# Final RMSNorm of the second-to-last tile, run subtile by subtile inside that tile's own iteration

## The chip, the cores and the metric

One Trainium2 chip runs the program on 8 cores. Each core works on its own tokens and never talks to another. The time is the device time of the slowest core, in microseconds (us). "PE" is TensorE (matrix multiply), "ACT" ScalarE, "DVE" VectorE, "POOL" GpSimd, "SP" the engine that issues the stores.

## What is computed

One layer of an encoder trunk and a final norm. Each core has 2048 prompt tokens and 32 sample tokens of width 1024. The first two stages (gated convolution with pooling, then a feed-forward block) are untouched here. The third stage and the final norm are:

```python
x = x + (p @ w_ple) * sigmoid(rms(x, g_ple) @ w_ple_gate)
y = x * rsqrt(mean(x * x) + 1e-6) * g_final
```

## The kernel before

The residual x stays in SBUF for the whole program, one slot of 128 tokens by 1024 per subtile (`xr`). Stage three loops over five tiles: p0 to p3 with 512 tokens (four subtiles s0 to s3 of 128 rows) and `smp` with 32 tokens (one subtile of 32 rows). A subtile is worked in two halves of 512 columns, so a prompt tile has eight groups, g0 to g7, and `smp` has two. Group g of `ple_main` is a fixed chain:

- PE: 2 matmuls (L775, p @ w_ple) into one PSUM bank, 8 matmuls (L779, the gate) into another. There are three banks of each kind, so PE can be at most three groups ahead of the engines that empty them.
- ACT: the sigmoid, L783 (called **sig** below).
- DVE: the product of the sigmoid and the first bank, L785 (**m**).
- POOL: the product added into `xr`, L788 (**a**).

The final norm of a tile (`final_steps`) is, per subtile, a square with a running sum on ACT, L802 (**sq**); then for the tile as a whole two tiny instructions on POOL, L807 (scale and epsilon) and L809 (**pow**, to the power -0.5), on 128 rows by 4 columns; then per subtile a scaling on DVE, L815 (**y**), into one of four output buffers, and its store from SP, L823 (`smp`: L820). Its inputs are the finished sums in `xr`, so it lags by one tile: while tile i is worked, the final norm of tile i - 1 is put between tile i's groups, its four sq ahead of g0 to g3, its pow behind g3, its y behind g4 to g7. The norm of p3 is thus put between the two groups of `smp`, and that of `smp` behind everything.

Between the groups g4 to g7 the next tile's normalized input is also transposed on PE and copied out on ACT (L288). Behind g7 stands `ple_pre` of the next tile: PE transposes its p (L752) and ACT copies that out (L756); the first matmul of the next tile reads that copy.

Nothing reorders the work: each engine gets its instructions in the order in which the Python program issues them, and each instruction carries waits on counters of the engines whose results it needs. Where a step stands in that program is therefore its place in the queue of its engine.

Of the kernel before, what the change touches and what calls it, by code (L numbers as in the profile page):

```python
# [7 lines left out]
AF = mybir.ActivationFunctionType  # L8
ALU = mybir.AluOpType

NCORES = 8
D = 1024
# [7 lines left out]
EPS = 1e-6  # L20
# [166 lines left out]
def build_program():  # L187
# [5 lines left out]
    def dout(name, shape):  # L193
        return nc.dram_tensor(name, list(shape), F32, kind="ExternalOutput").ap()
# [10 lines left out]
    y_p = dout("y_p", (NPT, D)); y_s = dout("y_s", (NSAMP, D))  # L205
# [6 lines left out]
    pg = Prog(nc)  # L212
# [18 lines left out]
    NSTAT = 8  # L231
# [9 lines left out]
    def xkey(slot):  # L241
        return ("x", slot)

    statflip = [0]
# [29 lines left out]
    def nstage_b_steps(tile, hb, hT, hTkey, tbanks, hbk="hb"):  # L274
        name, ntok, nsub, rows, xs0 = tile
        steps = []
        for cg in range(4):
            def step(cg=cg):
                bank = tbanks[cg % 2]
                tv = ps_bf(bank)  # L280
                fns = []
                for s in range(nsub):
                    for c in (2 * cg, 2 * cg + 1):
                        fns.append(lambda e, s=s, c=c, tv=tv: e.transpose(out=tv[:, c % 2, s * 128: s * 128 + rows],  # L284
                                                                          in_=hb[:rows, s, c * 128:(c + 1) * 128],
                                                                          identity=identb[:rows, :rows]))
                pg.op("pe", fns, reads=[(hbk, s) for s in range(nsub)] + [("const",)], writes=[("ps", bank)])
                pg.op("act", lambda e, tv=tv: e.activation(out=hT[:, 2 * cg:2 * cg + 2, 0:ntok], in_=tv[:, :, 0:ntok], func=AF.Copy),  # L288
                      reads=[("ps", bank)], writes=[hTkey])
            steps.append(step)  # L290
        return steps
# [77 lines left out]
    for gg in (3, 2, 1, 0):  # L369
        pg.dma("pool", lambda e, gg=gg: e.dma_start(out=win[:, :, 512 * gg:512 * (gg + 1)],  # L370
                                                    in_=w_in[:, 512 * gg:512 * (gg + 1)].rearrange("(k p) n -> p k n", p=128)),
               writes=[("win", gg)])
    pg.dma("sp", lambda e: e.dma_start(out=xr[:, 0:4, :], in_=xp[0:TS, :].rearrange("(s p) d -> p s d", p=128)),
           writes=[xkey(s) for s in range(4)])
# [178 lines left out]
    def get_n(k):  # L553
        if k not in nsteps:
            st = nst3_a_steps(k, MAIN[k]); n = MAIN[k][2]
            nsteps[k] = (st[:n], st[n], st[n + 1:])
        return nsteps[k]
# [4 lines left out]
    for kk in range(2):  # L562
        pg.dma("pool", lambda e, kk=kk: e.dma_start(out=wout[:, 4 * kk:4 * kk + 4, :],
                                                    in_=w_out[512 * kk:512 * (kk + 1), :].rearrange("(k p) n -> p k n", p=128)),
               writes=[("wout", kk)])
# [3 lines left out]
    for t in (1, 2):  # L569
        pg.dma("sp", lambda e, t=t: e.dma_start(out=xr[:, 4 * t:4 * t + 4, :],  # L570
                                                in_=xp[TS * t:TS * (t + 1), :].rearrange("(s p) d -> p s d", p=128)),
               writes=[xkey(4 * t + s) for s in range(4)], after=[halo_done])
    pg.dma("sp", lambda e: e.dma_start(out=xr[0:NSAMP, 16, :], in_=xs[:, :]), writes=[xkey(16)], after=[halo_done])
    pg.dma("sp", lambda e: e.dma_start(out=xr[:, 12:16, :], in_=xp[TS * 3:TS * 4, :].rearrange("(s p) d -> p s d", p=128)),
           writes=[xkey(12 + s) for s in range(4)])
# [16 lines left out]
    for i, tile in enumerate(MAIN):  # L592
# [13 lines left out]
        pre_g, post_g, tail = {}, {}, []  # L606
# [25 lines left out]
    if STOP_AFTER_PHASE >= 2:  # L632
# [61 lines left out]
        for j in range(NB):  # L694
            if j == 2:
                for kk in range(2):
                    pg.dma("pool", lambda e, kk=kk: e.dma_start(out=wgate[:, 4 * kk:4 * kk + 4, :],
                                                                in_=w_gate[512 * kk:512 * (kk + 1), :].rearrange("(k p) n -> p k n", p=128)),
                           writes=[("wgate", kk)])
# [28 lines left out]
    if STOP_AFTER_PHASE >= 3:  # L728
# [3 lines left out]
        def load_p(i, tile):  # L732
            name, ntok, nsub, rows, xs0 = tile
            if name == "smp":
                pg.dma("pool", lambda e: e.dma_start(out=pb[0:NSAMP, i % 2, 0, :], in_=psm[:, :]), writes=[("pb", i % 2)])
            else:
                t = int(name[1:])
                pg.dma("pool", lambda e, t=t: e.dma_start(out=pb[:, i % 2, :, :],
                                                          in_=pp[TS * t:TS * (t + 1), :].rearrange("(s p) n -> p s n", p=128)),
                       writes=[("pb", i % 2)])  # L740
# [3 lines left out]
        yrot = [0]; srot = [0]  # L744
# [50 lines left out]
        def final_steps(i, tile):  # L795
# [29 lines left out]
                steps.append(lambda s=s: ystep(s))  # L825
            return steps

        def merge(a, b):
            out = []
            for j in range(max(len(a), len(b))):  # L830
                if j < len(a):
                    out.append(a[j])
                if j < len(b):
                    out.append(b[j])
            return out

        nT = len(MAIN)
# [3 lines left out]
        def get_f(k):  # L841
            if k not in fsteps:
                st = final_steps(k, MAIN[k]); n = NSUB[k]
                fsteps[k] = (st[:n], st[n], st[n + 1:])
            return fsteps[k]

        def run(steps):
            for st in steps:
                st()
# [3 lines left out]
        for i, tile in enumerate(MAIN):  # L853
            if i + 1 < nT:
                load_p(i + 1, MAIN[i + 1])
            bg_act, bg_dve, pows = [], [], []
            post_g = {}
            ngrp = 2 * tile[2]
            nF = 0
            if i >= 1:  # L860
                sq, pwF, yF = get_f(i - 1); bg_act += sq; nF = len(sq)
            if i + 2 < nT:
                sq, pw, _ = get_n(i + 2); bg_act += sq; pows.append(pw)
            if i >= 1 and i + 1 < nT:
                bg_dve += get_n(i + 1)[2]
            tail = []
            if i >= 1:
                pa = -(-len(bg_act) // ngrp)
                gF = (nF - 1) // pa
                post_g.setdefault(gF, []).append(pwF)  # L870
                for q, st in enumerate(yF):
                    if gF + 1 + q < ngrp:
                        post_g.setdefault(gF + 1 + q, []).append(st)
                    else:
                        tail.append(st)
            if i + 1 < nT:
                k1 = (i + 1) % 2
                tsteps = nstage_b_steps(MAIN[i + 1], hb3[:, k1, :, :], hT3[:, k1, :, :], ("hT3", k1), (0, 1), hbk="hb2_%d" % k1)
                for q, st in enumerate(tsteps):
                    post_g.setdefault(min(ngrp - 1, max(0, ngrp - 4) + q), []).append(st)  # L880
            ple_main(i, tile, bg_act, bg_dve, post_g)
            for pw in pows:
                pw()
            run(tail)
            if i + 1 < nT:
                ple_pre(i + 1, MAIN[i + 1])
# [4 lines left out]
    if STOP_AFTER_PHASE < 3:  # L891
        for t in range(4):
            pg.dma("sp", lambda e, t=t: e.dma_start(out=y_p[TS * t:TS * (t + 1), :].rearrange("(s p) d -> p s d", p=128),
                                                    in_=xr[:, 4 * t:4 * t + 4, :]),
                   reads=[xkey(4 * t + s) for s in range(4)], store=True)
# [57 lines left out]
```

How the kernel before makes its waits and increments, by code:

```python
            def body(e):  # L156
                for waits, fns, inc in self.ops[engname]:
                    for sid, val in waits:
                        e.wait_ge(so[sid], val)
                    last = None
                    for f in fns:
                        last = f(e)
                    if inc is not None and last is not None:
                        last.then_inc(so[inc[0]], inc[1])
```

## Time and profile before

| what | us |
|---|---|
| two timed runs | 913.83 and 939.86 (median 926.85) |
| the profiled execution, its own time | 914.2 |
| its span, first to last instruction, slowest core (core 7) | 912.6 |
| the other cores' spans | 906.6 to 911.5 |
| PE busy in that span | 786.0 (86%) |
| POOL, ACT, DVE busy | 198.8, 266.7, 487.7 |

The profile shows one execution on core 7. The span is 1.6 us shorter than the time of the same execution. Stage three of core 7 lies from about 803 us to the end: p0 from 803.0, p1 from 827.3, p2 from 848.9, p3 from 872.2, `smp` from 893.3. Times in the rows count from the start of the span.

### The profile page before, as it was taken

What the parts mean: (1) busy time and instruction counts of PE and PEld (TensorE: products, weight loads), DVE (VectorE), ACT (ScalarE), POOL (GpSimd) and SP (SyncE); (2) the same over time, 40 slices, a digit from 0 to 9 for tenths busy, and PEclk for the clock granted to TensorE, in tenths of its full rate; (3) what the DMA queues carried; (4) which work ended last, traced back from release to release, by engine and by line L of the source; (5) the groups of instructions that cost most, each with busy time, mean ns of one, the idle gap of its engine ahead of it and who ended that gap; (6) DMA issues with size and microseconds to landing.
All of it is one profiled execution on the core that took longest, in us unless ns stands there. A gap on an engine that the chain in (4) does not pass through costs nothing.

```text
span 912.6 us, 12675 instructions; the slowest of 8 cores (906.6 to 912.6 us)
## 1 busy us (share of the span) xinstructions
PE 786.0 (86%) x4199; PEld 364.7 (40%) x4199; DVE 487.7 (53%) x687; ACT 266.7 (29%) x472; POOL 198.8 (22%) x214
## 2 busy tenths in 40 slices
PE   0349898989886789999999999999999998789993
PEld 0213343434343344444444444444444443334441
DVE  0218364552635275566556565565655657615755
ACT  1421413222242553111221112212121133157653
POOL 2218181633521100100000000000000000027865
PEclk9979899999986989999999999999999999989997
DMA  8998000000001050472303214032050000111324
GB/s 178 175 240 185 1 1 1 1 1 24 1 2 26 8 86 23 57 129 39 55 0 47 46 17 78 0 47 48 1 92 2 1 0 1 24 24 15 102 94 190
DMA packets 27237, 47.04 MB, mean 52 GB/s; under 512 B 1651, under 2 KB 16035, under 8 KB 27174
## 3 DMA queue, kind: packets, MB, share of 16 engines
q0 software_dynamic: 21776, 26.89, 20.0%
q1 hardware_dynamic: 5398, 19.35, 6.2%
q8 instruction: 35, 0.57, 0.2%
q14 instruction: 28, 0.23, 0.1%
HBM read 64.53 MB, written 8.59 MB: 80 GB/s over the span
## 4 chain that ended last, share of the span: by engine, by line
PE 74%; DVE 8%; DMA 6%; ACT 5%; issue 4%; POOL 1%; DVEq 0%; ACTq 0%; POOLq 0%; SPq 0%
PE ps L672 26%; PE ps L656 23%; PE ps L393 8%; PE ps L499 8%; PE ps L779 6%; DMA arena<-w_in 3%; DVE arena L456 2%; DVE arena L264 2%; DMA arena<-xp 2%; ACT arena L288 2%; PE ps L775 2%; PE ps L284 1%; DVE arena L447 1%; ACT arena L253 1%; DVE arena L462 1%
## 5 line engine op out<-in xcount | busy, mean ns | idle before, releaser
L672 PE MATMUL ps<-arena 128*128 128x512 bf16 (+1 forms) x1088 | 246.5, 384 | 5.5 <-DVE arena L677 5.3
L656 PE MATMUL ps<-arena 128*128 128x512 bf16 (+1 forms) x1280 | 238.1, 341 | 4.1 <-ACT arena L288 2.9
L677 DVE TENSOR_TENSOR arena<-arena,ps 128x512 f32<-128x512 f32 (+1 forms) x272 | 184.7, 686 | 47.0 <-PE ps L672 35.2
L661 ACT ACTIVATE arena<-ps 128x512 f32<-128x512 f32 (+1 forms) x160 | 82.6, 517 | 366.5 <-PE ps L656 342.5
L663 DVE TENSOR_TENSOR arena<-arena 128x512 bf16<-128x512 f32 (+1 forms) x160 | 93.5, 592 | 142.7 <-ACT arena L661 142.4
L656 PEld LDWEIGHTS ps<-arena 128*128 128x128 bf16 x1280 | 108.3, 98 | 130.9 <-issue 12.2
L672 PEld LDWEIGHTS ps<-arena 128*128 128x128 bf16 (+1 forms) x1088 | 105.6, 99 | 137.4 <-issue 21.2
L393 PE MATMUL ps<-arena 128*128 128x512 bf16 (+2 forms) x736 | 123.5, 324 | 38.7 <-ACT arena L421 22.4
L264 DVE SCALAR_TENSOR_TENSOR arena<-arena 128x1024 bf16<-128x1024 f32 (+2 forms) x52 | 66.3, 1323 | 72.0 <-POOL arena L260 68.5
L393 PEld LDWEIGHTS ps<-arena 128*128 128x128 bf16 x736 | 56.9, 100 | 104.0 <-issue 49.0
L499 PE MATMUL ps<-arena 128*128 128x512 bf16 (+1 forms) x272 | 70.7, 420 | 5.5 <-ACT arena L471 5.5
L288 ACT ACTIVATE arena<-ps 128x1024 bf16<-128x1024 bf16 (+2 forms) x64 | 52.5, 821 | 61.5 <-PE ps L284 59.8
L779 PE MATMUL ps<-arena 128*128 128x512 bf16 (+1 forms) x272 | 69.1, 400 | 0.0
L788 POOL TENSOR_TENSOR arena<-arena 128x512 f32<-128x512 f32 (+1 forms) x34 | 56.0, 1654 | 38.1 <-DVE arena L785 37.1
L253 ACT ACTIVATE arena<-arena 128x1024 bf16<-128x1024 f32 (+2 forms) x52 | 54.7, 1053 | 31.1 <-DMA arena<-xp 20.7
L409 POOL TENSOR_TENSOR arena<-arena 128x512 f32<-128x512 f32 (+7 forms) x50 | 53.8, 1076 | 35.4 <-ACT arena L421 30.4
L258 POOL TENSOR_SCALAR arena<-arena 128x4 f32<-128x4 f32 (+2 forms) x16 | 3.1, 191 | 252.4 <-ACT arena L253 237.8
L643 POOL DMA_DIRECT2D arena<-w_up x7 | 6.3, 904 | 228.7 <-PE ps L656 228.7
L503 DVE TENSOR_TENSOR arena<-arena,ps 128x512 f32<-128x512 f32 (+1 forms) x34 | 23.3, 687 | 59.4 <-PE ps L499 54.9
L284 PE MATMUL ps<-arena 128*128 128x128 bf16 (+2 forms) x416 | 35.3, 233 | 22.1 <-DVE arena L264 10.0
L785 DVE TENSOR_TENSOR arena<-ps,arena 128x512 f32<-128x512 f32 (+1 forms) x34 | 23.4, 687 | 40.7 <-ACT arena L783 27.1
L499 PEld LDWEIGHTS ps<-arena 128*128 128x128 bf16 (+1 forms) x272 | 27.9, 106 | 42.1 <-issue 19.1
(62 smaller groups left out, 374.6 us busy)
## 6 DMA issues: line engine op xcount, KB each, us to landing
arena<-xp SPq DMA_DIRECT2D x4, 2048.0 KB, 25.8
arena<-w_up POOLq DMA_DIRECT2D x8, 1024.0 KB, 9.2
arena<-w_down POOLq DMA_DIRECT2D x8, 1024.0 KB, 9.8
y_p<-arena SPq DMA_DIRECT2D x16, 512.0 KB, 2.7
arena<-w_in POOLq DMA_DIRECT2D x4, 1024.0 KB, 28.9
arena<-w_out POOLq DMA_DIRECT2D x2, 1024.0 KB, 30.6
arena<-w_gate POOLq DMA_DIRECT2D x2, 1024.0 KB, 18.4
arena<-pp POOLq DMA_DIRECT2D x4, 256.0 KB, 5.0
```

The costliest lines, as they stand in the source:

```text
L253: steps.append(lambda s=s: pg.op("act", lambda e: e.activation(out=junk[:rows, :], in_=xr[:rows, xs0 + s, :], func=AF.Square, accum_out=ss ...
L264: steps.append(lambda s=s: pg.op("dve", lambda e: e.scalar_tensor_tensor(out=hb[:rows, s, :], in0=xr[:rows, xs0 + s, :], scalar=rstd[:rows ...
L288: pg.op("act", lambda e, tv=tv: e.activation(out=hT[:, 2 * cg:2 * cg + 2, 0:ntok], in_=tv[:, :, 0:ntok], func=AF.Copy), reads=[("ps", bank ...
L393: fns.append(lambda e, k=k: e.matmul(PS[bank][:, 0:ntok], lhsT=win[:, k, col0:col0 + 128], rhs=hT1[:, k, 0:ntok], start=(k == 0), stop=(k ...
L499: fns.append(lambda e, k=k, ki=ki, s=s, hf=hf, b=b: e.matmul(PS[b][0:rows, :], lhsT=mix[:, k, s * 128:s * 128 + rows], rhs=wout[:, k, hf * ...
L656: fns = [lambda e, k=k, c=c, b=b: e.matmul(PS[b][:, 0:ntok], lhsT=UPB[j % 2][:, k, c * 128:(c + 1) * 128], rhs=h2T[:, k, t0:t0 + ntok], st ...
L661: pg.op("act", lambda e, b=b, rs=rs: e.activation(out=rtmp[:, rs, 0:ntok], in_=PS[b][:, 0:ntok], func=AF.Relu), reads=[("ps", b)], writes= ...
L663: pg.op("dve", lambda e, c=c, rs=rs: e.tensor_tensor(out=fT[:, w % 2, c, 0:ntok], in0=rtmp[:, rs, 0:ntok], in1=rtmp[:, rs, 0:ntok], op=ALU ...
L672: fns = [lambda e, k=k, s=s, hf=hf, b=b: e.matmul(PS[b][0:rows, :], lhsT=fT[:, w % 2, k, s * 128:s * 128 + rows], rhs=DNB[j % 2][:, k, hf ...
L677: pg.op("dve", lambda e, s=s, hf=hf, b=b: e.tensor_tensor(out=xr[:rows, xs0 + s, hf * 512:(hf + 1) * 512], in0=xr[:rows, xs0 + s, hf * 512 ...
L779: fns = [lambda e, k=k, s=s, hf=hf, bg=bg: e.matmul(PS[bg][0:rows, :], lhsT=hT3[:, i % 2, k, s * 128:s * 128 + rows], rhs=wgate[:, k, hf * ...
L788: pg.op("pool", lambda e, s=s, hf=hf, q=q: e.tensor_tensor(out=xr[:rows, xs0 + s, hf * 512:(hf + 1) * 512], in0=xr[:rows, xs0 + s, hf * 51 ...
```

## The change

Only the final norm of p3 is touched. It is no longer put between the groups of `smp`. A new function makes four chains, one per subtile, each with its own sq (L836), its own two POOL instructions on one column (L839, and the pow, L841), its own y (L844) and its own store (L849). Chain s is issued right behind the two groups of subtile s in p3's own iteration, that is behind g1, g3, g5 and g7. The final norm of p2 keeps its places in that iteration, behind or between the same groups. In the last iteration (`smp`) nothing of p3's norm is left. `smp`'s own norm is as before.

```diff
+        def final_eager(tile):
+            name, ntok, nsub, rows, xs0 = tile
...
+            for s in range(nsub):
+                def chain(s=s):
+                    skey = ("stat", k, s)
+                    pg.op("act", lambda e: e.activation(out=junk3[:rows, :], in_=xr[:rows, xs0 + s, :], func=AF.Square,
+                                                        accum_out=ssq[:rows, s:s + 1]),
+                          reads=[xkey(xs0 + s)], writes=[("junk",), skey])
+                    pg.op("pool", lambda e: e.tensor_scalar(out=std[:rows, s:s + 1], in0=ssq[:rows, s:s + 1], scalar1=1.0 / D, scalar2=EPS,
+                                                            op0=ALU.mult, op1=ALU.add), reads=[skey], writes=[skey])
+                    pg.op("pool", lambda e: e.tensor_tensor(out=rstd[:rows, s:s + 1], in0=std[:rows, s:s + 1], in1=mhalf[:rows, 0:1],
+                                                            op=ALU.pow), reads=[skey, ("const",)], writes=[skey])
+                    ys = yrot[0] % 4; yrot[0] += 1
+                    pg.op("dve", lambda e: e.scalar_tensor_tensor(out=ytile[:rows, ys, :], in0=xr[:rows, xs0 + s, :],
+                                                                  scalar=rstd[:rows, s:s + 1], in1=gbc_b[:rows, :],
+                                                                  op0=ALU.mult, op1=ALU.mult),
+                          reads=[xkey(xs0 + s), skey, ("gbc_b",)], writes=[("ytile", ys)])
+                    r0 = (xs0 + s) * 128
+                    pg.dma("sp", lambda e: e.dma_start(out=y_p[r0:r0 + 128, :], in_=ytile[:, ys, :]), reads=[("ytile", ys)], store=True)
+                out.append(chain)
+            return out
...
-            if i >= 1:
+            lag_final = i >= 1 and not (i == nT - 1 and nT >= 2)
+            if lag_final:
                 sq, pwF, yF = get_f(i - 1); bg_act += sq; nF = len(sq)
...
-            if i >= 1:
+            if i == nT - 2:
+                for sI, ch in enumerate(final_eager(tile)):
+                    post_g.setdefault(2 * sI + 1, []).append(ch)
+            if lag_final:
                 pa = -(-len(bg_act) // ngrp)
```

ACT's queue in p3, from the sq of p2's second subtile and sig of g1 on, before (L783 is a sig, L802 a sq of p2, L288 a copy of `smp`'s transposes):

```order
L802 ACTIVATE arena<-arena 128x1024
L783 ACTIVATE arena<-ps 128x512
L802 ACTIVATE arena<-arena 128x1024
L783 ACTIVATE arena<-ps 128x512
L802 ACTIVATE arena<-arena 128x1024
L783 ACTIVATE arena<-ps 128x512 x2
L288 ACTIVATE arena<-ps 128x2x32
```

The same place in the changed kernel (L836 is the sq of a subtile of p3):

```order
L802 ACTIVATE arena<-arena 128x1024
L783 ACTIVATE arena<-ps 128x512
L836 ACTIVATE arena<-arena 128x1024
L802 ACTIVATE arena<-arena 128x1024
L783 ACTIVATE arena<-ps 128x512
L802 ACTIVATE arena<-arena 128x1024
L783 ACTIVATE arena<-ps 128x512
L836 ACTIVATE arena<-arena 128x1024
L783 ACTIVATE arena<-ps 128x512
L288 ACTIVATE arena<-ps 128x2x32
```

A sq of p3 now stands behind the sig of g1 and of g3 (and likewise of g5 and g7), ahead of the next group's sig; the last one stands ahead of the copies L288 and L756 that `smp` needs.

DVE's queue in p3 and `smp`, before, from m of g0 on (L785 is m, L815 a y of the lagged norm):

```order
L785 TENSOR_TENSOR arena<-ps,arena 128x512 x5
L815 SCALAR_TENSOR_TENSOR arena<-arena 128x1024
L785 TENSOR_TENSOR arena<-ps,arena 128x512
L815 SCALAR_TENSOR_TENSOR arena<-arena 128x1024
L785 TENSOR_TENSOR arena<-ps,arena 128x512
L815 SCALAR_TENSOR_TENSOR arena<-arena 128x1024
L785 TENSOR_TENSOR arena<-ps,arena 128x512
L815 SCALAR_TENSOR_TENSOR arena<-arena 128x1024
L785 TENSOR_TENSOR arena<-ps,arena 32x512 x2
L815 SCALAR_TENSOR_TENSOR arena<-arena 128x1024 x4
L815 SCALAR_TENSOR_TENSOR arena<-arena 32x1024
```

The same place in the changed kernel, up to m of g7 (L844 is the y of a subtile of p3):

```order
L785 TENSOR_TENSOR arena<-ps,arena 128x512 x2
L844 SCALAR_TENSOR_TENSOR arena<-arena 128x1024
L785 TENSOR_TENSOR arena<-ps,arena 128x512 x2
L844 SCALAR_TENSOR_TENSOR arena<-arena 128x1024
L785 TENSOR_TENSOR arena<-ps,arena 128x512
L815 SCALAR_TENSOR_TENSOR arena<-arena 128x1024
L785 TENSOR_TENSOR arena<-ps,arena 128x512
L844 SCALAR_TENSOR_TENSOR arena<-arena 128x1024
L815 SCALAR_TENSOR_TENSOR arena<-arena 128x1024
L785 TENSOR_TENSOR arena<-ps,arena 128x512
L815 SCALAR_TENSOR_TENSOR arena<-arena 128x1024
L785 TENSOR_TENSOR arena<-ps,arena 128x512
```

Each y of p3 now stands directly behind the second m of its own subtile and ahead of the first m of the next; the four y that stood behind `smp`'s products are gone from there.

POOL's queue in p3, changed kernel, from a of g0 to a of g5 (before, the eight L788 were broken only by L807 and L809 of p2 behind g3):

```order
L788 TENSOR_TENSOR arena<-arena 128x512 x2
L839 TENSOR_SCALAR arena<-arena 128x1
L841 TENSOR_TENSOR arena<-arena 128x1
L788 TENSOR_TENSOR arena<-arena 128x512 x2
L839 TENSOR_SCALAR arena<-arena 128x1
L841 TENSOR_TENSOR arena<-arena 128x1
L807 TENSOR_SCALAR arena<-arena 128x4
L809 TENSOR_TENSOR arena<-arena 128x4
L788 TENSOR_TENSOR arena<-arena 128x512 x2
```

The two tiny instructions of a chain now stand behind every second addition.

## Rows read from the trace of the kernel before

**Rows 1.** Spans of the cores: span, mean granted clock of TensorE.

```profile
core 7: 912.6 us, clock 0.949
```

**Rows 2.** Stretches of core 7: length, busy us (instructions) per engine, granted clock, DMA.

```profile
872.20:893.30 21.10, 20.06 (x91) 8.42 (x92) 10.99 (x12) 9.48 (x22) 13.28 (x13) 0.92 0.20 78
893.30:912.60 19.30, 4.46 (x20) 1.81 (x20) 9.95 (x10) 6.31 (x12) 8.86 (x8) 0.69 0.45 176
```

**Rows 3.** The chain that ended last, its end: start, length, what.

```profile
898.62 0.49 ACT arena L783
...
905.49 2.12 DVE arena L815 x2
...
907.69 1.45 DVEq L899
```

**Rows 4.** Timeline of ACT in p3 and smp: start, length, [idle before, releaser].

```profile
887.44 0.60 ACT L783 ACTIVATE arena<-ps 128x512 f32<-128x512 f32 x1 [1.75 <-PE ps L284]
...
892.80 0.23 ACT L756 ACTIVATE arena<-ps 128x64 bf16<-128x64 bf16 x1
...
898.52 0.57 ACT L783 ACTIVATE arena<-ps 32x512 f32<-32x512 f32 x1
901.62 1.06 ACT L802 ACTIVATE arena<-arena 32x1024 bf16<-32x1024 f32 x1 [2.52 <-POOL arena L788]
```

**Rows 5.** Timeline of DVE in p3 and smp.

```profile
887.46 2.16 DVE L815 SCALAR_TENSOR_TENSOR arena<-arena 128x1024 f32<-128x1024 f32 x1 [0.95 <-POOL arena L809]
889.54 0.68 DVE L785 TENSOR_TENSOR arena<-ps,arena 128x512 f32<-128x512 f32 x1
890.14 1.27 DVE L815 SCALAR_TENSOR_TENSOR arena<-arena 128x1024 f32<-128x1024 f32 x1
...
899.34 0.68 DVE L785 TENSOR_TENSOR arena<-ps,arena 32x512 f32<-32x512 f32 x1 [2.08 <-ACT arena L783]
903.09 6.05 DVE L815 SCALAR_TENSOR_TENSOR arena<-arena 128x1024 f32<-128x1024 f32 x5 [3.08 <-POOL arena L809]
```

**Rows 6.** Timeline of POOL in p3 and smp.

```profile
874.45 0.55 POOL L260 TENSOR_TENSOR arena<-arena 32x1 f32<-32x1 f32 x1 [0.44 <-POOL arena L258]
...
880.17 1.26 POOL L788 TENSOR_TENSOR arena<-arena 128x512 f32<-128x512 f32 x1 [1.54 <-DVE arena L785]
...
887.28 1.26 POOL L788 TENSOR_TENSOR arena<-arena 128x512 f32<-128x512 f32 x1
890.43 6.53 POOL L788 TENSOR_TENSOR arena<-arena 128x512 f32<-128x512 f32 x3 [1.89 <-DVE arena L785]
...
900.22 1.25 POOL L788 TENSOR_TENSOR arena<-arena 32x512 f32<-32x512 f32 x1 [1.56 <-DVE arena L785]
...
901.89 1.02 POOL L809 TENSOR_TENSOR arena<-arena 128x4 f32<-128x4 f32 x1
903.00 0.18 POOL L807 TENSOR_SCALAR arena<-arena 32x1 f32<-32x1 f32 x1
903.33 1.45 POOL L809 TENSOR_TENSOR arena<-arena 32x1 f32<-32x1 f32 x1
```

**Rows 7.** Timeline of SP at the end: the last store.

```profile
909.22 0.33 SPq L820 DMA_DIRECT2D y_s<-arena  x1
```

**Rows 8.** Timeline of PE: first matmuls of p0 and of smp.

```profile
803.06 1.01 PE L775 MATMUL ps<-arena 128*128 128x512 bf16 x2 [1.37 <-ACT arena L756]
...
893.28 0.59 PE L775 MATMUL ps<-arena 128*32 128x512 bf16 x2 [1.04 <-ACT arena L756]
```

**Rows 9.** Stretches of core 7 about the start of p0 (columns as in Rows 2).

```profile
798.30:803.00 4.70, 0.61 (x8) 0.46 (x8) 0.00 (x0) 2.54 (x4) 0.00 (x0) 0.85 0.84 115
803.00:807.60 4.60, 4.54 (x11) 1.66 (x12) 0.00 (x0) 0.86 (x3) 0.00 (x0) 0.50 0.01 4
```

**Rows 10.** Timeline of ACT: the sigmoids of p0's first two groups.

```profile
807.58 0.60 ACT L783 ACTIVATE arena<-ps 128x512 f32<-128x512 f32 x1 [3.74 <-PE ps L779]
...
810.26 0.60 ACT L783 ACTIVATE arena<-ps 128x512 f32<-128x512 f32 x1 [1.04 <-PE ps L779]
```

More of the change, by code:

```diff
@@ L826, in final_steps @@
             return steps
+        def final_eager(tile):
+            name, ntok, nsub, rows, xs0 = tile
+            k = statflip[0]; statflip[0] = (statflip[0] + 1) % NSTAT
+            ssq = stat[:, k * 24: k * 24 + 8]; std = stat[:, k * 24 + 8: k * 24 + 16]; rstd = stat[:, k * 24 + 16: k * 24 + 24]
+            out = []
+            for s in range(nsub):
[17 more added lines that the diff above has]
+            return out
         def merge(a, b):
```

## The prediction

> **What bounds the kernel now.** The span of the slowest core comes first [rows 1], since every sum below is made against its 912.6 us. Next the busy times by stretch [rows 2]: in p3 PE works 20.06 of 21.10 us, so p3 is bound by PE, with 21.10 / 8 = 2.64 us for a group; in `smp` PE works 4.46 of 19.30 us, so the last 19 us are a tail of other engines. Then the end of the chain of waits [rows 3]: sigmoid, a run of y on DVE, and the wait for the last store. The timelines show why: five y stand in a row, 6.05 us [rows 5], behind a pow at 901.89 that serves the four subtiles of p3 [rows 6]; the last of the five is `smp`'s own. The store at 909.22 [rows 7] is followed by 3.38 us to the end of the span. So the change works in two places: it may shorten the tail, and it puts new waits into a stretch in which PE was never stopped.
>
> **What it takes from the tail.** Four y of p3, four sq, and the tiny pair on 4 columns leave `smp`. If p3 itself kept its time, the sq of `smp` would still start at 901.62, its L807 at 903.00, its pow at 903.33 [rows 4, 6]. With a pow of 0.55 (the one-column row at 874.45), 0.18 to the y (pow end 902.91, y at 903.09), a y of 1.27 and 0.08 to the store (909.14 to 909.22), the store would go out at 905.41 rather than 909.22: 3.8 us gained, no more.
>
> **What it adds to p3.** Every instruction of a chain waits for the one before it, on four engines in turn, and behind each on its engine stands the next group. The sq waits for the addition a of its subtile's second half; sig of the next group and the L288 copies wait behind it on ACT. The tiny pair waits for the sq; the next a waits behind it on POOL. The y waits for the pow; the next m waits behind it on DVE. That m is what the next a needs, and the next sq needs that a. It is a closed ring, once around per subtile, and PE's lead of three banks doesn't enter it.
>
> The ring from sq to sq, from rows [rows 4 to 6]: sq start to the scale on POOL 1.38 (901.62 to 903.00); to pow 0.33; pow 0.55; to y 0.18; y to the next m 1.20 (five y in 6.05, the last at a full 1.27: 4.78 / 4); m to its a 0.88 (899.34 to 900.22); two additions of 1.26, the second m being hidden under the first; to the next sq 0.15 (901.47 to 901.62). Sum 7.19 us per subtile, against 2 x 2.64 = 5.28 us that PE needs.
>
> The pow on 128 rows by 1 column isn't in the trace. Rows on 32 by 1 and 128 by 4 bound it, 0.55 and 1.02; I take 0.55, since the instruction's time should follow its one column, and keep 1.02 (and 1.45, the 32 by 1 row at 903.33 that ran beside the y's on DVE) for the range. From below, the added waits could cost nothing if PE's lead hid them, and that is a rival.
>
> Step by step:
> - The sq of s0 needs a of g1, which ends at 880.17 + 1.26 = 881.43, so it starts at 881.58. Up to there nothing differs.
> - s0 to s1: the plain ring, 7.19. The sq of s1 at 888.77.
> - s1 to s2: p2's tiny pair now follows on POOL and p2's first y stands between the two m. From the sq: pow ends at +2.26, y at +2.44, m of g4 at +3.64, its a at +4.52, by when p2's pow is done even if y slows it by the 0.90 that parts 1.45 from 0.55 (2.26 + 0.34 + 1.02 + 0.90 = 4.52). From an a to the next a with such a y between there is a row: 887.28 to 890.43, 3.15. Then 1.26 and 0.15. Round of 9.08; the sq of s2 at 897.85.
> - s2 to s3: pow ends at +2.26, y of s2 at +2.44, p2's second y at +3.64, m at +4.84, a at +5.72, now beside p2's third y, so at 2.18 (6.53 / 3 at 890.43). The last a takes 1.26, then 0.15. Round of 9.31; the sq of s3 at 907.16.
> - Out of p3: L288 and L756, which `smp` waits for, stand behind that sq. They follow its 1.38, and 0.48 lies between L756 and PE (892.80 to 893.28). [rows 8] So PE starts `smp` at 909.02 rather than 893.28, 15.7 late.
> - `smp` on PE: at the start of p0, after 4.70 us with 0.61 us of matmuls, the granted clock was 0.50 (1.2 GHz), and the second sigmoid began 7.20 us after the first matmul (803.06 to 810.26) [rows 8 to 10]. Here PE will have been idle for over 8 us: all it can do ahead of `smp` is a last transpose behind the L288 copies that follow the sq of s2, at about 897.85 + 1.38 = 899.2. So I take 7.20: sig at 916.22. At the clock of 2.4 GHz the 20 matmuls take 4.46 [rows 2], which is 2.6 less and stays in the range.
> - The rest of `smp`: sig to m 0.82, to a 0.88, to sq 1.40, to the scale 1.38, to pow 0.33, pow 0.55, 0.18, y 1.27, 0.08, and 3.38 to the end: 10.27. The span ends at 926.5.
>
> So p3 loses 15.7, the slow clock loses 2.6 more, the tail behind the last sigmoid gives back some, and the net is 926.5 - 912.6 = **+13.9 us**. The profiled execution took 914.2, so the forecast is **928 us**, 1.5% longer. The two runs shown lie 26 us apart with a median of 926.85; the profiled execution agrees with the shorter, 913.83, and the forecast is for such runs. About 2%, 18 us, is what a measurement of this kernel tells from no change.
>
> That a held instruction holds what stands behind it is seen before the change: m of g5 needed a sigmoid that ended at 888.04, but started at 889.54, behind the y at 887.46 that had waited for its pow [rows 4, 5]. The Trainium skill says the same, and by it this change is a bad one: "PSUM — Partial Sum Buffer", section "Engine vs sequencer instructions", calls the queues of ScalarE, VectorE and GpSimdE strictly first in, first out. With a queue that let later groups pass, the sum would be the gain of the tail alone.
>
> **The rivals.**
> - *Hidden.* PE's lead of three groups and idle time on ACT cover the rings, p3 ends as before, and only the tail's gain is left: 914.2 - 3.8 = **910 us**. It needs rounds under 5.28 us. For it: no engine but PE is over two thirds busy in p3 [rows 2]. Against it: 7.19 is a sum of latencies, not of work, and no row makes it 1.9 shorter.
> - *Collisions at each round* (slower by over 2%). DVE's y and POOL's instructions hold each other up: y at 887.46 began 0.18 after an addition and took 2.16, not 1.27, and the pow beside a y took 1.45, not 0.55 [rows 5, 6]. If all five pow take 1.45 (+4.5) and the y of three rounds 2.16 (+2.7), the time is 928 + 7.2 = **935 us**. It decides from about 4.5 us more than the sum. Against it: in the first round POOL has nothing to do while y runs, because its next a waits for the m behind that y. The Trainium skill's page "SBUF — State Buffer", section "SBUF: two separate sides", describes an exclusive lock that one of the two engines holds for a whole instruction; the 2.16 agrees, and by that rule the price falls only where both are started together.
> - *Between.* Part of a round is hidden in a way I don't see, and the time is 914 to 923. That the change doesn't do what it says is excluded by the order of the queues, which shows each chain at its place.
>
> **How the numbers follow.** The forecast has 0.72 (its own bounds: 925 with the full clock in `smp`, 930 with a pow of 1.02 on four rounds), collisions 0.15, hidden 0.07, between 0.06. The range 919 to 937 holds the forecast, the collisions and half of what lies between, and leaves out some 0.15. Slower by over 2% (above 932) are the collisions and the upper rim of the forecast, 0.20; faster by over 2% (below 896) nothing here reaches, 0.01; the rest, 0.79, is within 2%.
>
> **What would show it.** Right: in p3 the sq of p3 lie some 7, 9 and 9 us apart; the m behind each y of p3 waits for that y; PE shows waits for banks in p3 and one long wait of over 8 us ahead of `smp`, whose first group runs at 1.2 GHz; one y, not five, closes the span. Wrong: if the sq lie 5.3 us apart, the rings are hidden; if POOL's one-column pow takes about 1.4 or the y's about 2.1, the collisions rule; if PE starts `smp` early, ACT's copies aren't held by the last sq.

## The result: 1.4% longer, and the profile after

The changed kernel takes 927.67 us (median of seven runs), the kernel before 914.91 in the runs beside them; the ratio is 1.0141, 95% interval 1.0126 to 1.0156. The forecast was 928, within 2% and longer. (Medians here may include a run in which a whole die ran slower; ratios leave such runs out.)

The spans of the two slowest cores of the profiled execution, as in [rows 1]:

```profile
core 0: 926.7 us, clock 0.942
...
core 6: 926.8 us, clock 0.941
```

Core 6 in the two stretches of [rows 2], from the first matmul of p3 to that of `smp`, and from there to the end (busy us of PE, of its weight loads, of DVE, ACT and POOL, then clock and DMA):

```profile
874.37:910.94 36.57, 21.88 (x90) 8.86 (x91) 16.20 (x16) 13.26 (x29) 19.38 (x22) 0.78 0.29 116
910.94:926.80 15.86, 6.71 (x20) 2.34 (x20) 5.11 (x5) 2.32 (x4) 3.77 (x5) 0.72 0.20 74
```

p3 lasts 36.57 us where it lasted 21.10, with about the same work on PE: 21.88 against 20.06. No engine is over 60% busy in it. The stretch is made of waits. ACT's timeline has the four new squares (L836), each with the wait ahead of it:

```profile
883.76 1.06 ACT L836 ACTIVATE arena<-arena 128x1024 bf16<-128x1024 f32 x1 [2.48 <-POOL arena L788]
...
891.00 1.06 ACT L836 ACTIVATE arena<-arena 128x1024 bf16<-128x1024 f32 x1 [2.85 <-POOL arena L788]
...
900.06 1.06 ACT L836 ACTIVATE arena<-arena 128x1024 bf16<-128x1024 f32 x1 [6.83 <-POOL arena L788]
...
909.32 1.06 ACT L836 ACTIVATE arena<-arena 128x1024 bf16<-128x1024 f32 x1 [6.91 <-POOL arena L788]
...
910.48 0.21 ACT L756 ACTIVATE arena<-ps 128x64 bf16<-128x64 bf16 x1
915.52 0.59 ACT L783 ACTIVATE arena<-ps 32x512 f32<-32x512 f32 x1 [4.83 <-PE ps L779]
917.80 0.59 ACT L783 ACTIVATE arena<-ps 32x512 f32<-32x512 f32 x1 [1.70 <-PE ps L779]
```

Every square waits for an addition on POOL, for up to 6.91 us, and L756 stands behind the last. DVE's timeline has the same picture from the other side, an m (L785) directly behind each y (L844) that waited for a pow:

```profile
886.15 1.28 DVE L844 SCALAR_TENSOR_TENSOR arena<-arena 128x1024 f32<-128x1024 f32 x1 [4.01 <-POOL arena L841]
887.35 0.68 DVE L785 TENSOR_TENSOR arena<-ps,arena 128x512 f32<-128x512 f32 x1
...
893.37 1.28 DVE L844 SCALAR_TENSOR_TENSOR arena<-arena 128x1024 f32<-128x1024 f32 x1 [4.36 <-POOL arena L841]
894.58 0.68 DVE L785 TENSOR_TENSOR arena<-ps,arena 128x512 f32<-128x512 f32 x1
895.71 2.14 DVE L815 SCALAR_TENSOR_TENSOR arena<-arena 128x1024 f32<-128x1024 f32 x1 [0.45 <-POOL arena L809]
```

POOL, first and second pow on one column, and p2's on four:

```profile
885.41 0.57 POOL L841 TENSOR_TENSOR arena<-arena 128x1 f32<-128x1 f32 x1
...
892.64 0.56 POOL L841 TENSOR_TENSOR arena<-arena 128x1 f32<-128x1 f32 x1
...
893.63 1.91 POOL L809 TENSOR_TENSOR arena<-arena 128x4 f32<-128x4 f32 x1
```

PE, the two groups of `smp`, and below it SP, the last store:

```profile
910.94 1.01 PE L775 MATMUL ps<-arena 128*32 128x512 bf16 x2 [8.67 <-ACT arena L756]
911.75 3.62 PE L779 MATMUL ps<-arena 128*32 128x512 bf16 x8
```

```profile
924.53 0.33 SPq L820 DMA_DIRECT2D y_s<-arena  x1
```

PE stands still for 8.67 us and then takes 4.4 us (910.94 to 915.37) for a first group. The granted clock of the 8.6 us ahead of it and of that group was 0.50 (1.2 GHz):

```profile
902.30:910.90 8.60, 0.00 (x0) 0.00 (x0) 4.88 (x5) 1.48 (x5) 3.62 (x3) 0.50 0.45 184
910.90:915.50 4.60, 4.56 (x11) 1.59 (x12) 2.48 (x2) 0.00 (x0) 0.55 (x1) 0.50 0.34 138
```

### The profile page after: what moved, and what is told of

Same layout as the page of the kernel before. It is cut to its first block, busy times and chain, and to the rows that moved or that the text cites. A ratio compares the mean times of both kernels' runs of the same rounds, so it can differ in the third digit from the quotient of the medians.

```text
span 926.8 us, 12680 instructions; the slowest of 8 cores (916.3 to 926.8 us)
## 1 busy us (share of the span) xinstructions
PE 792.3 (85%) x4199; PEld 366.8 (40%) x4199; DVE 487.0 (53%) x687; ACT 266.4 (29%) x472; POOL 198.0 (21%) x220
## 4 chain that ended last, share of the span: by engine, by line
PE 73%; DVE 7%; DMA 7%; issue 5%; ACT 5%; POOL 3%; DVEq 0%; ACTq 0%; POOLq 0%; SPq 0%
PE ps L672 25%; PE ps L656 23%; PE ps L393 10%; PE ps L499 7%; PE ps L779 5%; DMA arena<-w_in 4%; POOL arena L788 2%; DMA arena<-xp 2%; DVE arena L456 2%; DVE arena L264 2%; ACT arena L288 2%; PE ps L284 1%; PE ps L775 1%; ACT arena L253 1%; DMA arena<-pp 1%
## 5 line engine op out<-in xcount | busy, mean ns | idle before, releaser
L264 DVE SCALAR_TENSOR_TENSOR arena<-arena 128x1024 bf16<-128x1024 f32 (+2 forms) x52 | 66.9, 1334 | 74.7 <-POOL arena L260 71.2
L288 ACT ACTIVATE arena<-ps 128x1024 bf16<-128x1024 bf16 (+2 forms) x64 | 52.5, 820 | 62.3 <-PE ps L284 60.5
L788 POOL TENSOR_TENSOR arena<-arena 128x512 f32<-128x512 f32 (+1 forms) x34 | 54.4, 1604 | 47.3 <-DVE arena L785 46.3
L284 PEld LDWEIGHTS ps<-arena 128*128 128x128 bf16 (+2 forms) x416 | 29.6, 107 | 38.9 <-issue 33.0
```

What stands on the lines that cost most here:

```text
L264: steps.append(lambda s=s: pg.op("dve", lambda e: e.scalar_tensor_tensor(out=hb[:rows, s, :], in0=xr[:rows, xs0 + s, :], scalar=rstd[:rows ...
L788: pg.op("pool", lambda e, s=s, hf=hf, q=q: e.tensor_tensor(out=xr[:rows, xs0 + s, hf * 512:(hf + 1) * 512], in0=xr[:rows, xs0 + s, hf * 51 ...
```

## The experiments

Two measures are used. The ratio is that of the time to the kernel before on the same chip. The window runs from p3's L756 on ACT to the end of the span, in the profiled execution, as the median of the eight cores; all that differs between the kernels lies in it. Before it is 39.9 us, in the changed kernel 51.9. Rounds are the times from each sq of p3 to the next, on one core of each run; its other cores agree to 0.03 us, except in the first round of *sigmoids ahead* (7.4 to 9.0; core 1 in the table) and the third of *last chain in smp*, which isn't given.

| kernel | ratio (95%) | window | rounds |
|---|---|---|---|
| predicted for the change | 1.015 | | 7.19, 9.08, 9.31 |
| the change | 1.0141 (1.0126 to 1.0156) | 51.9 | 7.24, 9.06, 9.26 |
| y one subtile later | 1.0127 (1.0100 to 1.0154) | 51.0 | 7.79, 9.02, 7.22 |
| sq alone | 1.0166 (1.0143 to 1.0188) | 54.9 | 6.94, 7.23, 7.21 |
| sigmoids ahead | 1.0174 (1.0153 to 1.0195) | 54.8 | 8.53, 9.06, 9.26 |
| sigmoids ahead, y later | 1.0108 (1.0087 to 1.0130) | 49.6 | 5.81, 9.02, 6.65 |
| p2's norm out of p3 | 1.0164 (1.0149 to 1.0179) | 54.3 | 7.25, 7.24, 7.16 |
| last chain behind ple_pre | 1.0116 (1.0088 to 1.0145) | 49.8 | 7.25, 9.07, 10.06 |
| last chain in smp | 1.0069 (1.0048 to 1.0091) | 46.2 | 7.24, 9.06 |
| PE filled | 1.0136 (1.0116 to 1.0156) | 51.5 | 7.25, 9.08, 9.28 |
| lagged | 1.0039 (1.0026 to 1.0053) | 43.4 | |
| tail split | 0.9965 (0.9952 to 0.9979) | 37.6 | |

**y one subtile later.** Is the y the link that closes the ring?

```diff
...
-                for sI, ch in enumerate(final_eager(tile)):
+                for sI, (ch, yp) in enumerate(final_eager(tile)):
                     post_g.setdefault(2 * sI + 1, []).append(ch)
+                    if 2 * sI + 3 < ngrp:
+                        post_g.setdefault(2 * sI + 3, []).append(yp)
+                    else:
+                        tail.append(yp)
```

> The changed kernel, with each y of p3 issued one subtile later (behind g3, g5, g7 and at the end of p3), sq and pow left where the change put them. Ring theory (DVE's y is a link of the closed ring sq - pow - y - m - a - sq): without that link a round is 1.38 + 0.33 + 0.55 + two additions of 1.26 (2.18 where a y runs beside) + 0.15, so about 5.0 us for the first and 6.4 to 8 for the two that share POOL with the norm of p2, instead of 7.2, 9.1 and 9.3. The start of smp comes 5 to 7 us earlier and the time is 921 us (919 to 923, ratio about 1.007). Rival, ACT alone (the loss is that sig waits behind the held sq on ACT): the sq wait for the same additions, so the time stays at 927 to 928 (ratio 1.014).

A miss for the ring theory as it stood: the first round grew from 7.24 to 7.79 and only the third fell; the ratio, 1.0127, can't be told from the 1.014 of the rival. ACT's timeline, core 6, shows what took the place of the y:

```profile
884.59 1.06 ACT L836 ACTIVATE arena<-arena 128x1024 bf16<-128x1024 f32 x1 [2.54 <-POOL arena L788]
...
886.88 0.58 ACT L783 ACTIVATE arena<-ps 128x512 f32<-128x512 f32 x1
887.36 1.05 ACT L802 ACTIVATE arena<-arena 128x1024 bf16<-128x1024 f32 x1
...
888.40 0.58 ACT L783 ACTIVATE arena<-ps 128x512 f32<-128x512 f32 x1
...
892.38 1.06 ACT L836 ACTIVATE arena<-arena 128x1024 bf16<-128x1024 f32 x1 [3.39 <-POOL arena L788]
```

The sigmoid of g3 comes 3.8 us behind the held sq, behind p2's sq as well; its m, its a and the next sq follow. That is a second ring, through ACT, about as long as the one through y: 6.94 us in the next experiment, and 7.79 here, where the second of its additions runs beside the y that was moved and takes 2.11 us (890.12 on POOL) rather than 1.26.

**sq alone.** The pow and y of p3 go back behind the products of `smp`; in p3 only the ring through ACT can be left.

```diff
...
-                for sI, ch in enumerate(final_eager(tile)):
+                fe = final_eager(tile)
+                for sI, (ch, pp_, yp) in enumerate(fe):
                     post_g.setdefault(2 * sI + 1, []).append(ch)
+            if i == nT - 1:
+                post_g.setdefault(ngrp - 1, []).extend(p_ for _, p_, _ in fe)
+                tail += [y_ for _, _, y_ in fe]
```

> The changed kernel, with only the four sq of p3 left inside p3; its pow and y go back behind the products of smp. Ring theory: only a loop through ACT and POOL is left (sq 1.25, two sigmoids 1.1, m 0.87, a 1.44, 0.15: 4.8 us, 7.0 in the first round because two sq of p2 stand in it), near what PE needs; but the last sq still holds L756, so smp starts some 6 to 8 us late rather than 15.7. Time 919 to 923 (ratio 1.005 to 1.010). Rival, ACT alone: all of the loss comes with the sq, so 927 to 928 or, with the four y back in the tail, more (930).

The time is the rival's 930, but neither theory had the parts right. In rounds two and three I had put one addition behind the sigmoids, where two stand, slowed to 2.2 us each by p2's y; so the ring through ACT alone is 7.2 us there, not 4.8. `smp`'s L756 starts 32.2 us after p3's own (median of the cores), 35.8 in the changed kernel, 20.2 before: the held sq alone costs 12.0 of the 15.6 us that p3 loses (11.4 on the four cores whose first sq came as early behind p3's L756 as the change's median, 9.1 us). The tail, though, got worse than before, by 3.0 us from `smp`'s L756 to the end, which is why the whole is slower than the change. From the second sigmoid to the last store it takes 13.13 us, against 10.69 before and 6.73 in the change: four pairs on one column, three of the pow beside a y, on core 2

```profile
917.07 1.45 POOL L844 TENSOR_TENSOR arena<-arena 128x1 f32<-128x1 f32 x1
...
918.94 1.44 POOL L844 TENSOR_TENSOR arena<-arena 128x1 f32<-128x1 f32 x1
```

where the kernel before had one pow on four columns for them. PE's two groups add 1.6 us (first matmul to second sigmoid 6.9, median, against 5.2 before), since the first again took 1.01 + 3.62 us behind its wait (core 2), and the end behind the last store gives back 1.0.

**Sigmoids ahead.** Matmuls and sigmoids of p3 are issued two groups ahead of m, a and the chains, so that ACT's hold stops mattering and the ring through y can be seen alone. `finish` issues the m and the a of a group and what stands behind it.

```diff
...
-                    for st in post_group.get(gi - 1, ()):
-                        st()
+                    late.append((gi - 1, s, hf, q, bp))
+                    if len(late) > ahead:
+                        finish(*late.pop(0))
+            while late:
+                finish(*late.pop(0))
...
-            ple_main(i, tile, bg_act, bg_dve, post_g)
+            ple_main(i, tile, bg_act, bg_dve, post_g, 2 if i == nT - 2 else 0)
```

> The changed kernel, with the matmuls and sigmoids of p3 issued two groups ahead of their m, a and chain, so that behind each sq of p3 on ACT stands only a sigmoid that is needed two groups later. The queues of DVE and POOL keep their order. Two-ring theory (the loop through y on DVE and the loop through sig on ACT are each about 7 us long and run side by side): with the loop through ACT gone the loop through y still sets 7.2, 9.1 and 9.3 us from sq to sq, the last sq still holds L756, and the time stays at 926 to 928 (ratio 1.012 to 1.015). Rival (the held ACT is the cause, the y are not): the rounds fall to 5 to 6 us and the time to 915 to 920.

Rounds two and three are those of the changed kernel to 0.01 us, with ACT waiting only 1.53 us ahead of the third sq (core 1): they don't need the ring through ACT, as the two-ring theory says. The first round missed, and with it the ratio (1.0174 against 1.012 to 1.015). Its sq now stands behind the sigmoid of g5, which waits for PE, which waits for a bank that m of g2 frees behind the first y:

```profile
881.67 0.60 ACT L796 ACTIVATE arena<-ps 128x512 f32<-128x512 f32 x1 [0.53 <-PE ps L792]
888.04 0.60 ACT L796 ACTIVATE arena<-ps 128x512 f32<-128x512 f32 x1 [5.77 <-PE ps L792]
888.53 1.05 ACT L845 ACTIVATE arena<-arena 128x1024 bf16<-128x1024 f32 x1
```

My sum had overlooked that issuing ahead brings PE's banks into the loop. On the three cores where the eight gate matmuls behind that bank took 1.89 us the round is still 7.4; on the five where they took 2.9 to 3.4, after a wait of 2.9, it is 8.5 to 9.0. So the 1.3 us come with the lower clock behind the wait. The first sq, now behind the sigmoid of g3, came 1.7 us later than in the change (10.72 against 9.05 behind p3's L756, medians).

**Sigmoids ahead and y later**, both edits together.

> As sig_ahead, and each y of p3 issued one subtile later as in y_later: both loops cut. Two-ring theory: the first round falls to 5.0 us (1.38 + 0.33 + 0.55 + 0.1 + two additions + 0.15), where one cut alone left 7.8 or 7.2; the second stays near 9.0, since the norm of p2 stands between its additions on POOL and DVE; the third falls to 6.8. From the first to the last sq 20.8 us against 25.6 in the changed kernel, time 922 to 924 (ratio about 1.009). Rival (one further wait that both cuts leave alone): the first round stays above 7.

The first round fell to 5.81, the second stayed at 9.02, the third fell to 6.65: with both rings cut, and only with both, the first falls below the 6.94 of the ring through ACT. It stays 0.8 above the 5.0 expected, since its two additions took 3.47 us (core 2) and not 2.52. The rival's single further wait is out. The second round needs neither ring: p2's own pow, y and additions are 9.0 us long behind the chain's pow.

**p2's norm out of p3.** Its pow and y go behind `smp`'s products.

```diff
...
+                if i == nT - 2:
+                    held = [pwF] + yF
+                else:
+                    post_g.setdefault(gF, []).append(pwF)
+                for q, st in enumerate(yF if i < nT - 2 else []):
...
+            if i == nT - 1:
+                tail += held
```

> The changed kernel, with the pow and the four y of p2's norm moved out of p3, behind the products of smp; p2's sq stay. Nothing but the chains of the change is left between p3's groups. If the plain ring of the prediction is right (7.19 us, and what the second and third round have beyond it is the norm of p2), all three rounds are 7.2 us. PE starts smp 4 us earlier, and the four y of p2 give 3.9 us back in the tail (from the last addition to the store 7.75 us before, 3.8 in the changed kernel), so the time stays at 926 to 929 (ratio 1.012 to 1.016). Rival (the second and third round are longer for reasons of their own, PE's clock or the transposes): they stay at 9.

All three rounds are the plain ring, 7.25, 7.24 and 7.16. The 1.8 and 2.1 us more in the changed kernel's second and third round are p2's norm, as the prediction put it. The time came out above the range I gave (930 against 926 to 929). The last store now goes out 1.2 us behind the four of p2, and from it to the end are 3.1 to 3.6 us over the cores, as before the change, where the changed kernel has 2.2 to 2.3.

**Last chain behind ple_pre**, so that L756 isn't held by the last sq, and **last chain in smp**, so that nothing of the last subtile is in p3.

```diff
...
-                for sI, ch in enumerate(final_eager(tile)):
+                fe = final_eager(tile)
+                for sI, ch in enumerate(fe[:-1]):
...
                 ple_pre(i + 1, MAIN[i + 1])
+            if i == nT - 2:
+                fe[-1]()
```

> The changed kernel, with the chain of the last subtile issued behind ple_pre of smp, so that ACT's L288 and L756 stand ahead of the last sq. All rings between subtiles stay. Ring theory: PE starts smp at about 903 instead of 910.9, and the two sigmoids wait behind the last sq, two y stand ahead of m of smp; the sq of smp comes 4.3 us earlier. Time 923.4 (922.5 to 925, ratio about 1.010): the late start of smp is only the last part of the loss. Rival (the loss is the late L756 and the slow clock behind it, not the rings): 915 to 919.

```diff
...
-                for sI, ch in enumerate(final_eager(tile)):
-                    post_g.setdefault(2 * sI + 1, []).append(ch)
+                fe = final_eager(tile)
+                for sI, st3 in enumerate(fe[:3]):
+                    post_g.setdefault(2 * sI + 1, []).extend(st3)
+            if i == nT - 1:
+                post_g.setdefault(1, []).extend(fe[3])
```

> The changed kernel, with the chain of the last subtile moved back behind the two groups of smp. The two rounds ahead of it stay at 7.2 and 9.1 us, but L756 is held by nothing, the last y's don't stand ahead of m of smp, and two y instead of one close the span. From p3's L756 to the end of the span 45.5 us against 51.9 in the changed kernel and 39.9 before; time 920 (918 to 922, ratio about 1.006). If the rounds between the first three subtiles cost nothing that reaches the end, the window is that of before, 39 to 41, and the time 913 to 915.

The first gave back 2.2 us of the window's 12, the second 5.7 (3.2 and 6.6 if the time is counted from the first sq of p3, whose own start varies, as the last section says); the rival of the first, that the late L756 is nearly all of the loss, is out by its ratio. With two rounds left in p3 the window is still 6.4 us over that of before (46.2 against 45.5 expected); on the three cores whose first sq came 9.1 us behind L756, as in the changed kernel, it is 45.1 to 45.3.

**PE filled.** What does the clock ahead of `smp` cost? The added matmuls change no output.

```diff
...
+            if i == nT - 2:
+                bf = (4, 5, 6)[srot[0] % 3]
+                pg.op("pe", [lambda e: e.matmul(PS[bf][:, :], lhsT=wgate[:, 0, 0:128], rhs=wgate[:, 1, 0:512],
+                                                start=True, stop=True) for _ in range(32)],
+                      reads=[("wgate", 0)], writes=[("ps", bf)])
```

> The changed kernel plus 32 matmuls of 512 columns on PE between the last transpose of p3 and the first matmul of smp, into the bank that smp's first group overwrites; they use weights that lie in SBUF and nothing reads them. They fill 7 us (8.6 if some run at the slower clock) of PE's wait of 8.67 us ahead of smp. If the clock costs what the prediction put down for it (first matmul to second sigmoid 6.9 us rather than 4.6), the time falls by 2.3 us to 925.4 (ratio 1.0115 or so). If the granted clock ahead of smp makes no difference to the end: 927.7.

On core 6 the granted clock of `smp`'s groups is now 1.00 (2.4 GHz), and the first group takes half as long:

```profile
902.93 8.56 PE L918 MATMUL ps<-arena 128*128 128x512 bf16 x31
911.73 0.59 PE L775 MATMUL ps<-arena 128*32 128x512 bf16 x2 [0.23 <-ACT arena L756]
912.16 1.89 PE L779 MATMUL ps<-arena 128*32 128x512 bf16 x8
```

First matmul to second sigmoid is 4.63 us there (911.73 to 916.36) against 6.86 (910.94 to 917.80), 2.2 less; on the other cores it is 4.6 as well, and from the first matmul to the last store the median of the cores falls by 2.0 us. From p3's first sq to the last store it falls by 1.5 us only, since on four cores the added matmuls ran for 9.7 to 9.9 us, and held the first group up by 0.9 to 1.1 us. Core 2 is one of them:

```profile
894.79 9.86 PE L918 MATMUL ps<-arena 128*128 128x512 bf16 x32
904.58 0.61 PE L775 MATMUL ps<-arena 128*32 128x512 bf16 x2
```

The ratio doesn't tell it from the change, and the window falls by 0.5 alone; the difference arises ahead of the first sq of p3, which came 10.2 us behind L756 (median) rather than 9.05, in work that the edit doesn't touch (see the last section). So the term is shown in the trace, on all eight cores, and not in the time.

**Lagged.** Each step one group behind the one that feeds it.

```diff
...
+                for sI, (sq_, pw_, y_) in enumerate(fe[:3]):
+                    post_g.setdefault(2 * sI + 2, []).append(sq_)
+                    post_g.setdefault(2 * sI + 3, []).append(pw_)
+                    if 2 * sI + 4 < ngrp:
+                        post_g.setdefault(2 * sI + 4, []).append(y_)
+            if i == nT - 1:
+                post_g.setdefault(0, []).append(fe[2][2])
+                post_g.setdefault(1, []).extend([fe[3][0], fe[3][1], fe[3][2]])
```

> The changed kernel's split into subtiles, but each step issued one group behind the one that feeds it: sq of subtile s behind the sig of g(2s + 2), its pow behind g(2s + 3), its y behind g(2s + 4); what doesn't fit any more (y of s2, all of s3) in smp behind its groups. No instruction stands ahead of work that could run, so p3 should keep its time within 2 us and the tail has two or three y fewer: from p3's L756 to the end 36.5 to 40 us (39.9 before), time 911 to 915 (ratio 0.996 to 1.001). Rival (any instruction added between p3's groups lengthens it, since POOL and DVE collide there): 918 or more.

It removes most of the loss but doesn't beat the kernel before, as I had expected it might. The time is the rival's, 918 or more (918.05 us in the profiled execution); whether the collisions that the rival names are the cause was not tested. A lag of one group isn't enough in the second half of p3, where POOL is behind PE. The sq of s2 stands behind the sigmoid of g6 and still waits, on core 1, with `smp`'s L756 behind it:

```profile
890.15 0.60 ACT L783 ACTIVATE arena<-ps 128x512 f32<-128x512 f32 x1 [0.81 <-PE ps L284]
896.00 1.06 ACT L836 ACTIVATE arena<-arena 128x1024 bf16<-128x1024 f32 x1 [5.24 <-POOL arena L788]
...
897.73 0.23 ACT L756 ACTIVATE arena<-ps 128x64 bf16<-128x64 bf16 x1
```

**Tail split**, built on the kernel before: p3 is left alone, and only the tail is put in another order.

```diff
...
+            if i == nT - 1:
+                pre = sq[:3] + [lambda: pwF(0, 3)]
+                bg_act = [lambda: run(pre)]
+                post_g[ngrp - 1] = [sq[3], lambda: pwF(3, 4)]
+                tail += yF
```

> The kernel before, p3 untouched; in smp the sq of p3's first three subtiles stand ahead of both sigmoids and their pow (3 columns) ahead of smp's additions, and only the sq and pow of the last subtile stand behind them. So three y can start right behind m of smp's second group, beside the sq, scale and pow of smp, instead of 1.6 us after its last addition. One addition collides with the first y and ends 0.6 to 0.9 us later. From p3's L756 to the end 37.5 us against 39.9, time 911.5 to 913 (ratio 0.997, 0.995 to 0.999). If the y were not what ends last: no difference (1.000).

It beats both kernels, the one before by 0.35%; the window is 2.3 us shorter than before, where the sum gave 2.4. The expectation speaks of the y alone, but they are only a part of it. From `smp`'s first matmul to its second sigmoid it gains 0.6 us (4.63 against 5.24), since no square stands between the two sigmoids any more; from there to the last store 0.7 (10.03 against 10.69); and behind the last store 1.0 (2.3 against 3.3, medians), since that store now goes out 1.9 us behind the one ahead and not 1.2. Three y now run while `smp`'s own norm is still on POOL and ACT, core 2:

```profile
898.12 0.68 DVE L785 TENSOR_TENSOR arena<-ps,arena 32x512 f32<-32x512 f32 x1 [0.80 <-ACT arena L783]
898.72 4.67 DVE L818 SCALAR_TENSOR_TENSOR arena<-arena 128x1024 f32<-128x1024 f32 x3
904.04 1.28 DVE L818 SCALAR_TENSOR_TENSOR arena<-arena 128x1024 f32<-128x1024 f32 x1 [0.65 <-POOL arena L812]
```

## Why the prediction was right, and where its account was short

- **What the change takes from the tail.** Right in kind. One y closes the span, not five; from the second sigmoid to the last store 6.73 us (917.80 to 924.53) against 6.89 in the sum.
- **The ring.** Right in size to 0.05 us in each round: 7.24, 9.06, 9.26 against 7.19, 9.08, 9.31. The pow on one column took 0.57, 0.56 and 0.55, the lower of the two bounds, which was a choice and not a row of the prediction; p2's pow beside a y took 1.91 (1.02 + 0.90 in the sum); p2's first y beside an addition 2.14, near the 2.16 of [rows 5]. That p2's norm is what the later rounds have beyond the plain ring was shown by taking it out. The Trainium skill's page "SBUF — State Buffer", section "SBUF: two separate sides", has DVE and GpSimd hold their shared port pair for a whole instruction each; the trace agrees, with 2.14 for a y that began 0.20 behind an addition and 1.28 for one alone.
- **"A closed ring, once around per subtile."** Short. There are two rings of about the same length: one through pow and y into the next m, which the prediction followed, and one through ACT, where the held sq delays the next sigmoid. Cutting the first leaves rounds of 7.8, 9.0 and 7.2, cutting the second leaves 9.06 and 9.26 as they were, cutting both is what brings the first to 5.8. The second round is 9.0 in all three, and only p2's norm out of p3 brings it to 7.2. The prediction named the sigmoid's wait and then summed one ring alone; the sum was right because the other is no longer (6.94, 7.23 and 7.21 with the squares alone), which it had not summed. An edit planned on that sum, to move the y, would have gained 1 us where it promised 6.
- **Out of p3.** From p3's L756 to `smp`'s first matmul core 6 takes 37.86 us; the sum had 38.14 (870.88 to 909.02) on core 7. Both cores began p3 late in the same way, with the first sq due 10.70 us behind L756 in the sum and 10.68 in the run; on five other cores it came at 9.0 to 9.1. The slowest core need not be such a one (in *y one subtile later* it has 9.05), so this agreement is in part luck.
- **The clock.** 0.50 as taken; 6.86 us to the second sigmoid against 7.20. The 2.6 us that the prediction puts on the slow clock are 2.7 by its own rows (7.20 less 4.46), and the filled PE shows 2.2 on this core, 2.0 as the median.
- **The end.** Mis-sized: from the last store to the end of the span 2.27 us (924.53 to 926.80), not the 3.38 taken from [rows 7]. In the kernel before, that store came right behind the four of p3; in the changed one the store ahead of it went out 10 us earlier. A much shorter gap does as well: in *sq alone* and *tail split* it was 1.9 us, and 2.2 to 2.4 were left to the end; with 1.2 us, before and in *p2's norm out of p3*, 3.1 to 3.6 were left. So the window was 53.7 us on the slowest core, 1.9 less than the sum's 55.6. The total agreed to 0.3 us (926.8 against 926.5) because the slowest core reached p3 2.2 us later (873.08 against 870.88 for L756), in parts of the kernel that the change doesn't touch. The agreement is better than the sum deserved.
- **The rivals.** *Hidden* is out: no round is under 7.2. *Collisions at each round* is out too: the y of p3 took 1.28 and the pow 0.56, since while they run the engine they could collide with waits for them. *Between*, 914 to 923, is out by the time.

What stays open: how the 3.5 us of the window that *lagged* still loses divide between its held sq and collisions of POOL and DVE was not taken apart.

## What to carry to other kernels

Before a step is moved nearer to its inputs, write down for each engine that it passes what stands behind it in that queue, and add up the loop from each held instruction back to the one that it waits for; a loop longer than the stage's period lengthens the stage by the difference, once per turn, however idle its engines look. Look for all such loops: two of about equal length hide each other, and cutting one gains next to nothing. Work that is late and off the path of the tiles belongs where nothing stands behind it, and 2.3 of the 3.8 us sought here were had by reordering the tail alone.

## What was not expected of the hardware

The granted clock at the start of p3 differed between cores that had waited the same time. In the changed kernel's execution PE stood still for 1.94 us ahead of p3 on cores 0 and 6 alike; the first eight gate matmuls then took 1.89 us on core 0 and 3.34 on core 6. The clock was 1.00 (876.03 to 878.40) on the one and 0.57 (874.40 to 878.40) on the other. The first sq of p3 came 9.06 us after L756 on the one and 10.68 on the other, and that difference stays to the end of the span.

Cores whose clock stayed up differ too: their first sq came at 9.0 to 9.1 or at 10.2 us. Core 6 of the filled PE is of the second kind, with L756 at 874.27, and 1.89 us for its first eight gate matmuls:

```profile
878.97 0.55 POOL L260 TENSOR_TENSOR arena<-arena 32x1 f32<-32x1 f32 x1 [0.44 <-POOL arena L258]
879.62 1.27 DVE L264 SCALAR_TENSOR_TENSOR arena<-arena 32x1024 bf16<-32x1024 f32 x1 [2.48 <-POOL arena L260]
```

POOL's last three additions of p2 ended 1.15 us later there, behind L756, than on a core of the first kind. `smp`'s own pow (L260) stands behind them at 4.70 us after L756 rather than 3.55, and L264 on DVE waits for it with p3's first m behind it.

Both differences are as large as some of the effects studied here, which is why windows are compared as medians of eight cores. The medians don't remove all of it: the median first sq came 9.05 us behind L756 in the change, and 10.2 in *y one subtile later*, *p2's norm out of p3*, both runs of the last chain and *PE filled*. Counted from the first sq to the end of the span, the medians are 42.8 us in the change and 41.8, 44.1, 39.6, 36.2 and 41.3 in those five; none of the verdicts above turns on it.
